# Encoder block on eight cores: gates computed behind attention tile by tile, later queries projected beside the first tile's attention

**Trace summary.** The page is one execution under the profiler, slowest core; times in us unless marked ns, Lnnn a source line. Parts: engine busy times, 40 slices in busy tenths (PEclk is TensorE's granted clock), DMA queues, the critical chain, the costliest instruction groups (busy, mean ns, idle before and its releaser), DMA issues.

```text
span 2690.7 us, 50653 instructions; the slowest of 8 cores (2654.5 to 2690.7 us)
## 1 busy us (share of the span) xinstructions
PE 2521.5 (94%) x17296; PEld 1220.5 (45%) x17296; DVE 1049.5 (39%) x1899; ACT 1365.9 (51%) x2334; POOL 440.7 (16%) x596
## 2 busy tenths in 40 slices
PE   5999989899799999999999999999999999999898
PEld 2444434344344444444444444444444444444333
DVE  3333201012343454345444543453444354435532
ACT  2222246465366556656565666556655655655211
POOL 3011012012210221122112211221131122102200
PEclk9889989999899999999999999999999999999999
DMA  9966387955883363346234532543264336322542
GB/s 187 188 133 142 85 215 165 184 144 195 191 162 99 142 212 116 97 146 228 99 99 160 198 115 83 198 173 108 82 221 147 110 101 244 123 93 79 212 131 96
DMA packets 164290, 397.10 MB, mean 148 GB/s; under 512 B 23936, under 2 KB 72832, under 8 KB 159952
## 3 DMA queue, kind: packets, MB, share of 16 engines
q1 hardware_dynamic: 104304, 308.48, 35.3%
q0 software_dynamic: 59744, 85.39, 16.5%
HBM read 357.09 MB, written 88.64 MB: 166 GB/s over the span
## 4 chain that ended last, share of the span: by engine, by line
PE 82%; DMA 8%; DVE 3%; issue 2%; ACT 2%; POOL 1%; SPq 1%; DVEq 0%; ACTq 0%; POOLq 0%
PE psf L958 23%; PE psf L973 12%; PE psf L881 12%; PE psf L855 8%; PE psf L913 5%; DMA g_scr<-gst 5%; PE psf L937 4%; PE psf L925 4%; PE psf L816 2%; PE psf L789 2%; PE psf L801 2%; PE psf L813 2%; PE psf L862 2%; PE psf L865 1%; PE psf L887 1%
## 5 line engine op out<-in xcount | busy, mean ns | idle before, releaser
L1038 ACT ACTIVATE Pt<-psf,cst 128x512 bf16<-128x512 f32 x1160 | 733.8, 684 | 354.8 <-PE psf L855 351.8
L958 PE MATMUL psf<-mT,Wr 128*128 128x512 bf16 x2816 | 702.3, 381 | 8.2 <-DVE tg L1267 3.9
L1041 ACT ACTIVATE Pt<-psf 128x512 bf16<-128x512 f32 (+1 forms) x572 | 322.4, 591 | 362.3 <-DVE psf L1155 218.8
L881 PE MATMUL psf<-kvv,Pt 128*128 128x129 bf16 x5664 | 442.1, 222 | 22.8 <-DVE ybb L1198 7.3
L881 PEld LDWEIGHTS psf<-kvv,Pt 128*128 128x128 bf16 x5664 | 368.1, 98 | 187.7 <-issue 68.2
L958 PEld LDWEIGHTS psf<-mT,Wr 128*128 128x128 bf16 x2816 | 239.3, 98 | 300.0 <-issue 96.5
L973 PE MATMUL psf<-Wr,hidT 128*128 128x512 bf16 x1408 | 352.9, 380 | 0.5 <-issue 0.2
L855 PE MATMUL psf<-qt,kvk 64*128 64x512 bf16 x1416 | 277.1, 387 | 26.1 <-ACT Pt L1041 13.3
L913 PE MATMUL psf<-Zt,Wg 128*128 128x512 bf16 x1024 | 257.9, 388 | 21.6 <-ACT gst L1050 21.6
L1267 DVE SCALAR_TENSOR_TENSOR tg<-tg,psf 128x512 f32<-128x512 f32 x176 | 120.7, 686 | 308.0 <-ACT tg L1068 308.0
L1155 DVE SCALAR_TENSOR_TENSOR psf<-wtab,psf 128x512 f32<-128x512 f32 x256 | 165.0, 690 | 114.1 <-PE psf L855 113.7
(11 more groups left out here) (116 smaller groups left out, 2119.1 us busy)
## 6 DMA issues: line engine op xcount, KB each, us to landing
Wr<-w_scr SPq DMA_DIRECT2D x320, 512.0 KB, 4.2
g_scr<-gst SPq DMA_DIRECT2D x128, 256.0 KB, 5.0
sgG<-g_scr SPq DMA_DIRECT2D x64, 512.0 KB, 12.3
kvv<-v_scr POOLq DMA_DIRECT2D x16, 1032.0 KB, 8.3
xt<-x SPq DMA_DIRECT2D x32, 512.0 KB, 7.2
kvk<-k_scr POOLq DMA_DIRECT2D x16, 1024.0 KB, 5.3
h<-x SPq DMA_DIRECT2D x32, 512.0 KB, 5.6
out<-h SPq DMA_DIRECT2D x32, 512.0 KB, 3.2
```

Of the source, the lines that this page charges most:

```text
L881: ins = pe.matmul(PS3[:, ob, oo:oo + 129], lhsT=Pt[n % 2][:rows, s, qb * 128:(qb + 1) * 128], rhs=va, start=(it["first"] and ri % 3 == 0), ...
L958: ins = pe.matmul(bank(rbank(name)), lhsT=w[:, c * 256 + f % 2 * 128:c * 256 + (f % 2 + 1) * 128], rhs=mT[:, c, :], start=(c == 0), stop=( ...
L1038: act.activation(out=Pt[n % 2][:, half, :], in_=PS3[:, sbank(n, half), :], func=AF.Exp, scale=0.125, bias=cst[:, col:col + 1]).then_inc(a_ ...
L1041: act.activation(out=Pt[n % 2][:rows, half, :], in_=PS3[:rows, sbank(n, half), :], func=AF.Exp, scale=0.125).then_inc(a_p, 1)
```

**Old kernel.**

| what | value |
|---|---|
| device time, median of 3 (range) | 2671.6 us (2666.24 to 2970.01) |
| the profiled execution: its own time / its span | 2692.48 us / 2690.7 us |
| spans of the 8 cores in it | 2654.5 to 2690.7 us |
| PE / ACT / DVE / POOL busy | 2521.5 (94%) / 1365.9 (51%) / 1049.5 (39%) / 440.7 (16%) us |
| bytes moved | 397.10 MB; HBM read 357.09 MB, written 88.64 MB |
| chain that ended last | PE 82%, DMA 8% (of which `g_scr<-gst` 5%) |

**Task.**

```python
proj = h @ w_in            # h: rms-normed input; columns: qa 512, ka 512, va 512, qb 512, kb 128, vb 128, ga 1024, gb 1024
y_a = differential_attention(qa, ka, va, ...)     # 4 heads, ALiBi, all keys
y_b = windowed_gqa(qb, kb, vb, sink)              # 8 heads, 2 kv heads, window 128
merged = sigmoid(ga) * (y_a @ w_ba) + sigmoid(gb) * (y_b @ w_bb)
h = x + merged @ w_o
h = h + swiglu(rms_norm(h), w_gate, w_up, w_down) # hidden width 2816
return rms_norm(h)
```

**Modification.** The gates of tile T become part of tile T's fill, ahead of and between its `Y` steps; their weights become 8 more units of the weight ring per tile (50 instead of 42). Their tanh goes straight to an SBUF buffer (5 of them, `NSG`), and `g_scr`, its stores and its loads go. The normed tiles 1 to 7 are stored to DRAM in the first phase (`z_scr`, bf16) and each is loaded back into `Zt[0]` once the gates of the tile before it are done. The first phase projects queries of tile 0 alone; those of tiles 1 to 7 (56 jobs of 8 matmuls) are the fill beside attention of tile 0, copied out of PSUM by DVE. `Wg`, 32 KB of each partition, is no longer loaded whole; SBUF is laid out anew for it.

```diff
@@ first_order
-        for h in range(4):
-            job("Q", t, h, "a")
+        if t == 0:
+            for h in range(4):
+                job("Q", t, h, "a")
...
-        for r in range(4):
-            job("QB", t, r, "a")
+        if t == 0:
+            for r in range(4):
+                job("QB", t, r, "a")
@@ fill_steps
     if T < 0:
-        for t in range(8):
-            for f in range(8):
-                for br in range(2):
-                    for part in range(2):
-                        yield "G", t, f, br, part
-        yield ("gates_done",)
+        for t in range(1, 8):
+            for i in range(8):
+                for part in range(2):
+                    yield "Q", t, i, part
         return
+    ahead = NSG - 1
+    for f in range(ahead):
+        for br in range(2):
+            for part in range(2):
+                yield "G", T, f, br, part
     for f in range(8):
         for br in range(2):
+            if f + ahead < 8:
+                for part in range(2):
+                    yield "G", T, f + ahead, br, part
             yield "Y", T, f, br
@@ Order.may
-            if it["tile_start"] and it["T"] == 1:
-                return ("G", 0, 7, 1, 1) in done
+            if it["tile_start"] and it["T"] >= 1:
+                return ("Q", it["T"], 7, 1) in done
@@ program_tensor
+            elif k == "Q":
...
+                wq = Wq if i < 4 else Wqb
+                for c in range(4 * part, 4 * part + 4):
+                    ins = pe.matmul(bank(rbank(name)), lhsT=wq[:, c, i % 4 * 128:(i % 4 + 1) * 128], rhs=Zt[t][:, c, :],
+                                    start=(c == 0), stop=(c == 7))
...
             elif k == "G":
...
+                if f == 0 and br == 0 and part == 0 and T > 0:
+                    pe.wait_ge(d_z, 16 * T)
+                w = weights(unit(T, "G", f // 2, br))
                 for c in range(4 * part, 4 * part + 4):
-                    ins = pe.matmul(bank(rbank(name)), lhsT=Wg[:, c, br * 1024 + f * 128:br * 1024 + (f + 1) * 128],
-                                    rhs=Zt[t][:, c, :], start=(c == 0), stop=(c == 7))
+                    ins = pe.matmul(bank(rbank(name)), lhsT=w[:, c * 256 + f % 2 * 128:c * 256 + (f % 2 + 1) * 128],
+                                    rhs=Zt[0][:, c, :], start=(c == 0), stop=(c == 7))
@@ program_scalar
-                if g >= 4:
-                    act.wait_ge(d_gst[g % 4], 16 * (g // 4))
-                act.activation(out=gst[g % 4][:, :], in_=bank(rbank(st[:4])), func=AF.Tanh, scale=0.5).then_inc(a_free, 1)
+                if f >= NSG:
+                    act.wait_ge(p_m, 8 * T + f - NSG + 1)
+                act.activation(out=sgG[f % NSG][:, br, :], in_=bank(rbank(st[:4])), func=AF.Tanh, scale=0.5).then_inc(a_free, 1)
@@ program_vector
+            elif k == "Q" and st[3] == 1:
...
+                ve.tensor_copy(out=qst[qb][:, i % 4, :], in_=bank(rbank(st[:3]))).then_inc(v_free, 1)
@@ program_gpsimd: cast units, 12 in the first phase, 24 beside the queries, 14 beside tile 0's gu steps
-            elif kb >= 12 and kb % 2 == 0:
-                cast_unit((kb - 12) // 2)
+            elif kb >= 10 and kb % 2 == 0:
+                cast_unit((kb - 10) // 2)
...
+            elif k == "Q" and st[3] == 1 and st[2] % 2 == 1 and st[1] * 4 + st[2] // 2 < 28:
+                cast_unit(12 + (st[1] - 1) * 4 + st[2] // 2)
+            elif k == "gu" and st[1] == 0 and st[3:] == (0, 1) and st[2] < 14:
+                po.wait_ge(t_job, ring[st[:4]]["j"] + 1)
+                cast_unit(36 + st[2])
@@ program_sync
+                if t > 0:
+                    sp.wait_ge(v_zh, 5 + 4 * t)
+                    sp.dma_start(out=z_scr[t].rearrange("p (c n) -> p c n", n=512), in_=Zt[t][:]).then_inc(d_zst, 16)
...
-            if k == "G" and st[4] == 1:
...
-                sp.dma_start(out=g_scr[g // 2, :, br, :], in_=gst[g % 4][:]).then_inc(d_gst[g % 4], 16)
...
+            elif k == "G" and st[2:] == (7, 1, 1) and st[1] < 7:
...
+                sp.dma_start(out=Zt[0][:], in_=z_scr[T + 1].rearrange("p (c n) -> p c n", n=512)).then_inc(d_z, 16)
```

More of the change, by code:

```diff
@@ L26 @@
 NW = 9
-UNITS = 42
+UNITS = 50
+NSG = 5
 SBUF_LO, SBUF_HI = 16512, 229344
@@ L192, in ring_job @@
         return step[:4], step[4] == 0, step[4] == 1
+    if k == "Q":
+        return step[:3], step[3] == 0, step[3] == 1
     if k == "W":
@@ L282, in emit @@
                 return
[L283 to L286, removed]
+            if k == "Q":
+                self.bank[b] = self.run("dve", ["job"], 0.69) + 0.1
+                if st[2] == 7:
+                    rd["q", st[1]] = self.bank[b] + 15.0
+            elif k == "G":
+                self.bank[b] = rd["gt", st[1:4]] = self.run("act", ["job"], 0.6) + 0.1
             elif k in ("yt", "bt"):
@@ L315, in emit @@
                     self.later.append(("fsq", T, blk))
-                    if blk == 3:
-                        for f in range(2, 7):
-                            rd["sg", T + 1, f] = rd["job"] + 3.0 + 3.0 * (f - 1)
     def other(self, st):
@@ L343, in other @@
             rd["x", T, blk] = rd["lx", T, blk] + 6.0
[L344 to L347, removed]
     def needs(self, st):
@@ L624, in build_nc @@
     xs = [A1.alloc("xs", [128, D], BF16) for _ in range(2)]
-    qst = [A1.alloc("qst", [128, 4, 512], BF16) for _ in range(2)]
     kst = A1.alloc("kst", [128, 4, 512], BF16)
@@ L629, in build_nc @@
     lamj = A1.alloc("lamj", [128, 2, 64], F32)
[L631 to L638, removed]
+    B = Arena(nc, area_g + 8192, SBUF_HI)
     B.n = 300
@@ L641, in build_nc @@
     QTb1 = B.alloc("qtb1", [128, 4, 512], BF16)
-    sgD = [B.alloc("sgG", [128, 2, 512], F32) for _ in range(2)]
-    Wr = [B.alloc("Wr", [128, 2048], BF16) for _ in range(4)]
+    Wr14 = [B.alloc("Wr", [128, 2048], BF16) for _ in range(4)]
     h1 = B.alloc("h1", [128, 4, D], F32)
@@ L649, in build_nc @@
     hidT = B.alloc("hidT", [128, 22, 512], BF16)
-    Wr += [B.alloc("Wr", [128, 2048], BF16) for _ in range(NW - 4)]
+    Wr0 = B.alloc("Wr", [128, 2048], BF16)
+    qst_at = B.off
+    Wr58 = [B.alloc("Wr", [128, 2048], BF16) for _ in range(NW - 5)]
+    Wr = [Wr0] + Wr14 + Wr58
+    G = Arena(nc, area_g, qst_at)
+    G.n = 200
+    Zt = [G.alloc("Zt", [128, 8, 512], BF16) for _ in range(8)]
+    assert G.off <= hid_at
+    G.off = hid_at
+    Wq = G.alloc("Wq", [128, 8, 512], BF16)
+    Wqb = G.alloc("Wqb", [128, 8, 512], BF16)
+    Q = Arena(nc, qst_at, SBUF_HI)
+    Q.n = 500
+    qst = [Q.alloc("qst", [128, 4, 512], BF16) for _ in range(4)]
     H = Arena(nc, hid_at, B.off)
     H.n = 400
-    sgH = [H.alloc("sgG", [128, 2, 512], F32) for _ in range(5)]
-    sgG = sgD + sgH
+    sgG = [H.alloc("sgG", [128, 2, 512], F32) for _ in range(NSG)]
     QT = [QT0, QT1]
@@ L670, in build_nc @@
     v_ss, p_ss, p_rs2, p_rsf = sem("v_ss"), sem("p_ss"), sem("p_rs2"), sem("p_rsf")
-    d_wk, d_wkvb, d_wv, d_wq, d_wqb, d_wg = sem("d_wk"), sem("d_wkvb"), sem("d_wv"), sem("d_wq"), sem("d_wqb"), sem("d_wg")
+    d_wk, d_wkvb, d_wv, d_wq, d_wqb = sem("d_wk"), sem("d_wkvb"), sem("d_wv"), sem("d_wq"), sem("d_wqb")
     t_first, a_first, v_first = sem("t_first"), sem("a_first"), sem("v_first")
-    d_kst, d_vst, d_qst, d_scr = sem("d_kst"), sem("d_vst"), [sem("d_qst0"), sem("d_qst1")], [sem(f"d_scr{i}") for i in range(4)]
+    d_kst, d_vst, d_zst, d_z = sem("d_kst"), sem("d_vst"), sem("d_zst"), sem("d_z")
+    d_qst, d_scr = [sem(f"d_qst{i}") for i in range(4)], [sem(f"d_scr{i}") for i in range((UNITS + 5) // 6)]
     d_tab, d_q, d_kv = sem("d_tab"), [sem("d_q0"), sem("d_q1")], [sem("d_kv0"), sem("d_kv1")]
@@ L677, in build_nc @@
     t_job, a_free, v_free = sem("t_job"), sem("a_free"), sem("v_free")
-    d_gst = [sem(f"d_gst{i}") for i in range(4)]
     d_w, t_u = [sem(f"d_w{i}") for i in range(NW)], sem("t_u")
-    d_sg, d_x, d_out = [sem(f"d_sg{i}") for i in range(7)], [sem(f"d_x{i}") for i in range(4)], [sem(f"d_out{i}") for i in range(4)]
+    d_x, d_out = [sem(f"d_x{i}") for i in range(4)], [sem(f"d_out{i}") for i in range(4)]
     p_m, a_sq2, v_hs, a_tg, a_sqf, v_o = sem("p_m"), sem("a_sq2"), sem("v_hs"), sem("a_tg"), sem("a_sqf"), sem("v_o")
@@ L708, in freed, with load_q_at @@
         return ring[name]["free"][1]
[L710 to L714, removed]
     def unit(T, kind, *a):
+        if kind == "G":
+            pair, br = a
+            return T * UNITS + (0, 2, 4, 8)[pair] + br * (1, 1, 2, 1)[pair]
         if kind == "Y":
             f, br = a
-            return T * UNITS + (f // 4) * 2 + br
+            return T * UNITS + (5 + 2 * br if f < 4 else 10 + br)
         if kind == "W":
             half, part = a
-            return T * UNITS + 4 + half * 2 + part
+            return T * UNITS + 12 + half * 2 + part
         if kind == "gu":
             f, sel = a
-            return T * UNITS + 8 + f // 2 * 2 + sel
+            return T * UNITS + 16 + f // 2 * 2 + sel
         half, k = a
[L728 to L734, removed]
```

(154 more changed lines are left out.)

64 lines of the change are left out of this document (10 added, 54 removed).

**Forecast.** The prediction took TensorE to bound the kernel nearly everywhere, so its clock and gaps count. Terms 14 + 5 + 27 + 10 + 10 - 15 = 51 us saved gave 2620 us, range 2580 to 2670.

**Effect.** Run time went up by 1.1%.

The changed kernel is slower by about 1%: it took 2697.69 and 2696.61 us, the kernel before 2671.6 and 2666.24 us; the ratio is 1.0106, with a 95% interval of [1.0061, 1.015]. Executions in which the cores of one die showed a lower clock (up to 3082.11 us) are left out.

What follows compares the result with a forecast made beforehand.

Steps and rivals of the forecast that it cites:

- 113 us shorter by the queries that leave it: First phase: 448 query matmuls of 0.22 us at clock 0.88 leave 113 us, returning as 99 us beside attention.
- so it should be partly short of data: 15 us lost: First phase: a third shorter with nearly the same DMA work, at a share of 0.67 before; 15 us lost.
- 14 us were to be saved: Moved queries: 113 us leave the first phase at clock 0.88 and come back as 99 us beside attention.
- 27 us plus 10 us were to be gained there: Gates: 27 us from the stall behind them (19 idle, some 8 clock), 10 us from idle time where tanh awaited stores.
- 5 us more by the clock at which the gates run: 1024 gate matmuls leave 320 to 685 us (clock 0.97) for the eight fills, about even: 5 us saved.
- the 10 us come back that were counted at the waits for stores: Gate stretch: of 27 us idle time, where tanh waited for stores, 10 us counted back.
- The ends of the tiles: Tile ends and last fill (22 us idle PE): gates are work that waits for no attention; 10 us saved.
- The way to slower that was named: Fills: tanh (597 ns each) ahead of exps in ScalarE's queue, two banks; PE waits all 76 us, about 2697 us.
- a small term: The sum's 15 us loss for a shortened first phase partly short of data.

**Why the prediction was wrong.**

It gave 2620 us (2580 to 2670) from a sum of 51 us gained; the changed kernel took 2697 us, about 1% more than before. It has as many matmuls as before, so all depends on gaps and clock, and these were sized wrong, one stretch above all. By the medians of the eight cores 24 us were lost, 75 us away from the forecast: 38 us in the first phase, 29 us beside tile 0's attention and in its fill, 10 us at the ends of the tiles (less 2 us of rounding in the price of a matmul).

**Main cause: the first phase.** It was said to get 113 us shorter by the queries that leave it, and 15 us of that were to be lost again to a lack of data. At full clock the moved matmuls are 97 us, and the phase became only 60 us shorter (306.0 to 246.0 us, medians of eight cores): 37 us were lost. The queries had been the work behind which the last norm and transpose of each tile were done and the loads of x caught up. With those steps placed earlier and the 12 weight casts taken out of the phase it ended at 209.7 us, so that 36 of the 37 us are shown to be these two things (one execution, eight cores, 205.1 to 212.6 us). With only one of them mended it ended at 235 us or 237.5 us. The step that failed is "so it should be partly short of data: 15 us lost": the loss was 37 us. The DMA share was looked at, the order of the steps at the tile's end was not, nor the clock that falls behind their waits. With the queries back in the first phase PE hardly stood still in it (257 of 260 us busy on core 6).

**The clock of the first phase.** 14 us were to be saved because the queries would leave a stretch at a clock of 0.88. That clock was the profiled core's own, and that core was the slowest of an execution of 2692.48 us, where two others took 2671.6 and 2666.24 us. Of the eight cores of that execution six had 1.00 there; here core 2 and core 5 of the kernel before:

```profile
80.00:120.00 40.00, 40.00 (x258) 21.03 (x257) 18.13 (x24) 11.63 (x24) 5.53 (x13) 1.00 1.04 197
```

```profile
80.00:120.00 40.00, 40.00 (x202) 19.08 (x201) 13.60 (x18) 10.16 (x20) 4.09 (x10) 0.81 0.98 183
```

On most cores there was nothing to save. The change even made the clock worse: with PE stopped at each tile end it was granted 0.92 over 40 to 246 us on core 6, some 16 us lost of the phase (part of the 37). With the casts out of the phase, where no wait before the K projections was longer than 2.9 us on that core, it was still 0.92. The Trainium skill, "TensorE: Matmul & The Clock Gate", section "HAM oscillation", says that short waits for data which recur let a kernel fall to the low clock again and again. The trace agrees: waits of about 3 us came back at each tile, and 0.76 was granted from 120 to 160 us on core 2, the stretch with the 14 us wait.

**The stall behind the gates.** 27 us plus 10 us were to be gained there, and 5 us more by the clock at which the gates run. The stall did go, but the stretch gained 13 us, not 42: 24 casts of weights, issued beside tile 0's attention from 255 to 366 us and landed by 447 us (core 6), delayed a load of K and V by about 39 us (42.1 us to landing, 3.2 us with half of the casts), and PE stood for 16.9 us. With half of these casts issued later the stretch gained 16 us more, 29 in all. Nor did the 10 us come back that were counted at the waits for stores: where PE had waited 7.9 to 11.4 us for the gates' copies at their start, it now waits 7.2 to 9.8 us for the queries' copies, since DVE makes them and waits for attention's tables first. The rest of the 42 us was not traced. The direction was right, and what was missed is that the casts delay loads that are needed next. The Trainium skill, "DMA: Bandwidth & Descriptors", section "Issuing engines are not separate DMA queues", says that transfers share the same 16 DMA engines and interleave whoever starts them. The loads of x in the first phase agree with that: SyncE issues them and GpSimd the casts, and they landed in 11.5 us beside the casts and in 5.9 us without them. The late load of K and V is not explained by that alone: in the same 40 us SyncE's stores of 512 KB landed in 10.6 and 10.9 us, and this load of 193.5 KB, issued by GpSimd behind its casts, in 42.1 us.

**The ends of the tiles.** 10 us were to be gained, and nothing was: the seven other fills grew by 193.7 us, as much as 7 x 128 gate matmuls at 0.216 us take. In the last fill, PE's wait before the output product did fall; core 2 before, then core 6 after:

```profile
2497.56 12.21 PE L937 MATMUL psf<-Wr,mT 128*128 128x512 bf16 x48 [4.70 <-POOL mT L1429]
```

```profile
2536.43 10.52 PE L968 MATMUL psf<-Wr,mT 128*128 128x512 bf16 x48 [2.52 <-POOL mT L1449]
```

Such 2 us are given back elsewhere; where was not traced.

**The way to slower that was named** (PE waits for all of the tanh, 76 us, which gives 2697 us) did not happen: PE waited 2.2 us for them. That its time is the measured one is chance; the kernel came out slower for a cause that stood in the sum as a small term.

**What the change is worth at best here.** With the norm and transpose steps earlier and half of the casts beside tile 0's attention issued later, the kernel took as long as before (ratio 0.9994, 95% interval [0.9979, 1.001]). With those casts issued later and the queries left in the first phase, so that only the gates move, it took 1.7% more than before; up to 0.6% of that is a wait for the first gates' weights that this kernel alone has. No kernel that was run is clearly faster than the one before.

**What to carry to other kernels.**

When work is moved out of a stretch that shows no gap, ask what latency it hides: follow the chain of the next tile (load, square, root, norm, transpose, copy) through the in-order queues, and see where it would end without the moved work. Do the same for DMA: transfers that stay behind in a shortened stretch raise its share, and the small load that is needed next lands late, in this trace above all where the same engine issued it. When a copy out of PSUM changes its engine, see what that engine waits for first. And before a term is built on the clock of a stretch, look at the other cores.

**What the runs showed of the hardware.**

- In one execution of the kernel before, two of eight cores (4 and 5, of one die) had a granted clock of 0.81 for 160 us (74 to 235 us) of gapless matmuls and the six others full clock, for the same instructions. These two ended the phase at 333 and 334 us, the others at 299 to 307 us.
- Twice as many casts (24 for 12) beside the same attention took the median landing time of those of `w_ff_gate` from 11.8 to 58.4 us, that of a 387 KB load of the same issuing engine from 6.6 to 44.9 us and that of a 193.5 KB one from 3.2 to 42.1 us. Stores of 512 KB that another engine issued while the last of these was under way landed in 10.6 to 10.9 us.
- A wait of 2.95 us, with one of 0.82 us and eight transposes just before it (core 6, the casts behind the first phase), was followed by a granted clock of 0.50 for 3.4 us: 32 matmuls took 10.01 us instead of 7.07 us.
- Two causes of PE stalls in one stretch do not add: mended one by one they gave 11 and 8.5 us, together 36 us, and the clock returned to 0.99 only with both (0.92 on core 6 with either one).
